# Reordering the pooling, merge, residual and embedding stages of one hybrid decoder layer

### Which function is being tuned?

```python
h = _rmsnorm(x, g_pre_mix)
u_pool, q, k, v, o_pre, i_pre, f_pre, gate_pre = jnp.split(h @ w_in, split_idx, axis=-1)
a, new_buf = _pool_mix(u_pool, pool_buf, start_pos, w_pool_grp, s_pool)   # window means 2, 4, 8, 16, then w_grp
hm, C, n, m = _mlstm(q, k, v, ig, lf, C0, n0, m0)                         # chunked recurrence, new states are outputs
bm = sigmoid(o_pre) * _rmsnorm(hm, g_head)
g_a, g_b = jnp.split(sigmoid(gate_pre), 2, axis=-1)
merged = g_a * (a @ w_pa) + g_b * (bm @ w_pb)
x = x + _rmsnorm(merged @ w_out, g_post_mix)
h2 = _rmsnorm(x, g_pre_ffn)
f = (silu(h2 @ w_gate) * (h2 @ w_up)) @ w_down                            # hidden width 5632
x = x + _rmsnorm(f, g_post_ffn)
x = x + sigmoid(x @ w_ple_gate) * (p @ w_ple)                             # per-layer embedding
```

### Which lines change?

- Pooling stage: VectorE takes two side steps before a window's waits and one inside it, where it took three before. SyncE sends two state outputs (CP) and nP of the second pair of heads after the third window's input load and not before the first.
- Merge: the gate `ga` and the product `ya` swap PSUM banks, and at the first unit the waits for the pooling stage stand behind the `ga` matmuls.
- Gate and up: ScalarE's and VectorE's last two residual steps and the sums behind them, all at unit 7, are spread over units 7, 8 and 9.
- Down: the residual steps of the chunk before are divided 2, 6, 6, 2 over units 12 to 15 (2, 5, 5, 4), the column sum is taken at `kc` 12 (20), and SyncE's last read-back stands between two quarters of the next load.
- Embedding: the residual steps of the third chunk start one unit later, at 1, 1, 2, 2, 2, 2, 2, 2, 1, 1 a unit; the sum that makes `y` is GpSimd's for the first 12 units.

```diff
@@ -136,8 +136,9 @@
 GU_FIRST = [min(i for i, u in enumerate(GU_SEQ) if u[1] == c) for c in range(3)]
 DN_SEQ = [(b, c) for b in range(12) for c in range(3)] + [(b, c) for c in range(3) for b in range(12, 16)]
 PL_SEQ = [(b, c) for c in range(3) for b in range(6)] + [(b, c) for b in range(6, 16) for c in range(3)]
-PL_POST = (1, 1, 2, 1, 2, 1, 2, 2, 1, 2, 1)
-DN_POST = ((0, 1), (2, 3, 4, 5, 6), (7, 8, 9, 10, 11), (12, 13, 14, 15))
+PL_POST = (1, 1, 2, 2, 2, 2, 2, 2, 1, 1)
+DN_POST = ((0, 1), (2, 3, 4, 5, 6, 7), (8, 9, 10, 11, 12, 13), (14, 15))
+PL_POOL = 12
 DN_KEPT = 12
 FBACK = ((0, 2), (2, 3), (3, 5), (5, 9), (9, 12))
 
@@ -870,15 +871,15 @@
         pe.wait_ge(*at("wmg%d" % (c % 2), c))
         for t0, n in ((0, 512), (512, 512), (1024, 64)):
             bb = (it % 2) * 4
-            pga, pgb, pya, pyb = (bank(bb + k, n) for k in range(4))
-            if it == 0:
-                pe.wait_ge(*at("pool_act", "bank", nu - 1))
-                pe.wait_ge(*at("sample_dve", 3, "bmT"))
+            pya, pgb, pga, pyb = (bank(bb + k, n) for k in range(4))
             if it >= 2:
                 pe.wait_ge(*at("merge_act", "a", it - 2))
             for kc in range(16):
                 ins = pe.matmul(pga, w[:, kc, :], L.hT[:, kc, HALO + t0:HALO + t0 + n], start=kc == 0, stop=kc == 15)
             ins.then_inc(*up("merge_pe", "ga", it))
+            if it == 0:
+                pe.wait_ge(*at("pool_act", "bank", nu - 1))
+                pe.wait_ge(*at("sample_dve", 3, "bmT"))
             if it >= 2:
                 pe.wait_ge(*at("merge_act", "b", it - 2))
             for kc in range(16):
@@ -920,8 +921,9 @@
                 pe.wait_ge(*at("merge_dve", "mg", 45 + c))
             if m == 0:
                 pe.wait_ge(*at("merge_act", "b", 46))
-            if m in (1, 2):
-                pe.wait_ge(*at("merge_dve", "ya", 45 + m))
+                pe.wait_ge(*at("merge_dve", "ya", 46))
+            if m == 2:
+                pe.wait_ge(*at("merge_dve", "ya", 47))
             if m >= 3:
                 pe.wait_ge(*at("out_act", "y", m - 3))
             pe.wait_ge(*at("wout%d" % q))
@@ -994,7 +996,7 @@
         if it >= 6:
             pe.wait_ge(*at("down_act", "f", it - 6))
         for kc in range(44):
-            if b == 12 and c > 0 and kc == 20:
+            if b == 12 and c > 0 and kc == 12:
                 norm3(c - 1)
             ins = pe.matmul(bank(it % 6, n), L.wdt[b % 4][:, kc, :], L.actc[c][:, kc, :], start=kc == 0, stop=kc == 43)
         ins.then_inc(*up("down_pe", "f", it))
@@ -1294,7 +1296,7 @@
                 act.wait_ge(*at("pool_pool", "psst", 1))
             if it >= 2:
                 act.wait_ge(*at("merge_dve", "mg", it - 2))
-            act.activation(L.sga[(it + 1) % 2][:, 0:n], bank(bb, n), AF.Sigmoid).then_inc(*up("merge_act", "a", it))
+            act.activation(L.sga[(it + 1) % 2][:, 0:n], bank(bb + 2, n), AF.Sigmoid).then_inc(*up("merge_act", "a", it))
             act.wait_ge(*at("merge_pe", "gb", it))
             act.activation(L.sgb[(it + 1) % 2][:, 0:n], bank(bb + 1, n), AF.Sigmoid).then_inc(*up("merge_act", "b", it))
             it += 1
@@ -1365,10 +1367,8 @@
         s_ = L.sil[it % 2][:, 0:n]
         act.wait_ge(*at("gu_dve", "gate", it))
         act.activation(s_, s_, AF.Silu).then_inc(*up("gu_act", it))
-        if 1 <= it < 8:
+        if 1 <= it < 9:
             residual(2, it - 1)
-            if it == 7:
-                residual(2, 7)
 
     def rsqrt3(c):
         dst = L.rs3[:, 0:CH[c][1]]
@@ -1416,14 +1416,14 @@
         n = CH[c][1]
         act.wait_ge(*at("ple_pe", it))
         if it >= 4:
-            act.wait_ge(*at("ple_dve", "y", it - 4))
+            act.wait_ge(*at("ple_dve" if it - 4 >= PL_POOL else "ple_pool", "y", it - 4))
         elif it < 2:
             act.wait_ge(*at("down_dve", "acc", 47))
         else:
             act.wait_ge(*at("fst%d" % (it - 2), it + 7))
         act.activation(L.sg[it % 4][:, 0:n], bank((it % 3) * 2, n), AF.Sigmoid).then_inc(*up("ple_act", it))
-        if 1 <= it < 12:
-            for _ in range(PL_POST[it - 1]):
+        if 2 <= it < 12:
+            for _ in range(PL_POST[it - 2]):
                 features(2, next(todo))
 
 
@@ -1804,6 +1804,8 @@
         g, j = c // 2, c % 2
         w = WINDOW[g]
         u, z, e = L.uT[g % 2][:, j, :], L.zT[g % 2][:, j, :], L.ext[g % 2]
+        side.tick()
+        side.tick()
         for t3 in range(3):
             dve.wait_ge(*at("pool_act", "bank", U_EVAC[3 * k + t3]))
         dve.wait_ge(*at("ext%d" % (g % 2), g))
@@ -1840,8 +1843,6 @@
 
     side.rate = 0.6
     for k, c in enumerate(U_ORDER):
-        for _ in range(3):
-            side.tick()
         window_means(k, c)
     side.rest()
 
@@ -1854,7 +1855,7 @@
             dve.wait_ge(*at("merge_act", "b", it))
             dve.tensor_tensor(sb, sb, bank(bb + 3, n), ALU.mult).then_inc(*up("merge_dve", "yb", it))
             dve.wait_ge(*at("merge_pe", "ya", it))
-            dve.tensor_tensor(sa, sa, bank(bb + 2, n), ALU.mult).then_inc(*up("merge_dve", "ya", it))
+            dve.tensor_tensor(sa, sa, bank(bb, n), ALU.mult).then_inc(*up("merge_dve", "ya", it))
             if it == 0:
                 dve.wait_ge(*at("pool_pool", "ppst", 1))
                 dve.wait_ge(*at("pool_pool", "psst", 1))
@@ -1985,15 +1986,13 @@
                 dve.wait_ge(*at(X1_OUT[16 + q], 2, q))
             dve.wait_ge(*at("out_act", "h2T", 2, 7))
         dve.tensor_tensor(L.actc[c][:, fc, :], s_, u_, ALU.mult).then_inc(*up("gu_dve", "act", it))
-        if 1 <= it < 8:
+        if 1 <= it < 9:
             residual(2, it - 1)
             if it >= 3:
                 add2(2, it - 2)
-            if it == 7:
-                residual(2, 7)
-                add2(2, 6)
-                add2(2, 7)
-                fold("acc2", L.acc2, 2)
+        if it == 9:
+            add2(2, 7)
+            fold("acc2", L.acc2, 2)
         if it >= 12:
             side.tick()
     side.rest()
@@ -2042,17 +2041,16 @@
     todo = iter(range(16))
     for it, (b, c) in enumerate(PL_SEQ):
         n = CH[c][1]
-        if 1 <= it < 12:
-            for _ in range(PL_POST[it - 1]):
+        if 2 <= it < 12:
+            for _ in range(PL_POST[it - 2]):
                 residual3(2, next(todo))
         s_, y_ = L.sg[it % 4][:, 0:n], L.yb[it % 6][:, 0:n]
         dve.wait_ge(*at("ple_act", it))
         dve.tensor_tensor(s_, s_, bank((it % 3) * 2 + 1, n), ALU.mult).then_inc(*up("ple_dve", "e", it))
-        dve.wait_ge(*at("ple_dve", "e", it))
-        if it >= 6:
+        if it >= PL_POOL:
+            dve.wait_ge(*at("ple_dve", "e", it))
             dve.wait_ge(*at("y%d" % (it % 6), it - 6))
-        dve.wait_ge(*at("down_dve", "x2", c, b))
-        dve.tensor_tensor(y_, s_, L.x2c[c][:, b, :], ALU.add).then_inc(*up("ple_dve", "y", it))
+            dve.tensor_tensor(y_, s_, L.x2c[c][:, b, :], ALU.add).then_inc(*up("ple_dve", "y", it))
 
 
 def pool_program(pool, L, S):
@@ -2309,6 +2307,14 @@
             pool.dma_start(out=L.pTt[i][:, :, 0:n], in_=L.pT_in[i].rearrange("p (a b) -> p a b", a=2)[:, :, 0:n]).then_inc(
                 *landed("pT%d" % i))
     for it, (b, c) in enumerate(PL_SEQ):
+        if it < PL_POOL:
+            n = CH[c][1]
+            pool.wait_ge(*at("ple_dve", "e", it))
+            if it >= 6:
+                pool.wait_ge(*at("y%d" % (it % 6), it - 6))
+            pool.wait_ge(*at("down_dve", "x2", c, b))
+            pool.tensor_tensor(L.yb[it % 6][:, 0:n], L.sg[it % 4][:, 0:n], L.x2c[c][:, b, :], ALU.add).then_inc(
+                *up("ple_pool", "y", it))
         if c == 2 and b + 6 < 16:
             pool.wait_ge(*at("ple_pe", it))
             ple_load(b + 6)
@@ -2355,6 +2361,12 @@
             yield
             yield
 
+    def state_out(h):
+        pair, hp = h // 2, h % 2
+        sp.wait_ge(*at("step_dve", pair, "C out", hp))
+        sp.dma_start(out=L.CP[h].rearrange("(dc p) e -> p dc e", p=128),
+                     in_=L.Zst[:, hp, :].rearrange("p (d e) -> p d e", d=2)).then_inc(*landed("CP%d" % hp, pair))
+
     def prompt(pair, side):
         sp.wait_ge(*at("proj_pe", pair, PROJ_LAST[10]))
         sp.dma_start(out=flat(L.gh), in_=L.g_head[:, pair * 1024:(pair + 1) * 1024].partition_broadcast(128).rearrange(
@@ -2362,10 +2374,8 @@
         for i in range(16):
             tt, hp = STEPS[i]
             h = pair * 2 + hp
-            if tt == 7:
-                sp.wait_ge(*at("step_dve", pair, "C out", hp))
-                sp.dma_start(out=L.CP[h].rearrange("(dc p) e -> p dc e", p=128),
-                             in_=L.Zst[:, hp, :].rearrange("p (d e) -> p d e", d=2)).then_inc(*landed("CP%d" % hp, pair))
+            if tt == 7 and pair == 0:
+                state_out(h)
             side.tick()
 
     side = Pace(samples(0), 0.75)
@@ -2376,8 +2386,6 @@
     side.rest()
     side = Pace(samples(1), 0.75)
     prompt(1, side)
-    sp.wait_ge(*at("step_dve", 1, "n out", 1))
```

(11 more changed lines are left out.)

### What did one profiled run look like?

One profiled execution on the slowest core, in us unless ns is written; L12 is line 12 of the kernel. 1 busy time (PEld: TensorE's weight loads), 2 busy tenths in 40 slices (PEclk: granted clock), 3 DMA queues, 4 the chain that ended last, 5 costly groups with the idle time before them and its releaser, 6 DMA issues.

```text
span 2428.5 us, 45649 instructions; the slowest of 8 cores (2418.6 to 2428.5 us)
## 1 busy us (share of the span) xinstructions
PE 2358.9 (97%) x18040; PEld 1488.2 (61%) x18175; DVE 892.6 (37%) x1774; ACT 511.8 (21%) x924; POOL 339.0 (14%) x613
## 2 busy tenths in 40 slices
PE   6999999999899999999999999999999999999999
PEld 5756875795454444445665666666666666666555
DVE  4542136215562111111366444444444410002653
ACT  5421025105322111111464100000000011112321
POOL 2010115214420000000010111111111111110110
PEclk9999999999999999999999999999999999999999
DMA  8431613991673444543476787888778654443873
GB/s 216 137 59 33 108 33 50 158 153 19 111 121 66 84 86 79 104 92 61 112 180 166 153 187 174 187 180 186 185 177 194 171 101 88 81 81 83 211 143 88
DMA packets 132867, 297.17 MB, mean 122 GB/s; under 512 B 13298, under 2 KB 46706, under 8 KB 127090
## 3 DMA queue, kind: packets, MB, share of 16 engines
q0 software_dynamic: 69808, 171.01, 42.3%
q1 hardware_dynamic: 56642, 112.05, 14.5%
q10 hardware_dynamic: 6208, 11.18, 1.2%
HBM read 400.98 MB, written 56.85 MB: 189 GB/s over the span
## 4 chain that ended last, share of the span: by engine, by line
PE 89%; DVE 4%; DMA 3%; issue 3%; ACT 1%; DVEq 0%; POOL 0%; SPq 0%; ACTq 0%; POOLq 0%
PE ps L964 25%; PE ps L999 11%; PE ps L698 5%; PE ps L885 5%; PE ps L880 5%; PE ps L892 5%; PE ps L930 4%; PE ps L754 4%; PE ps L1022 4%; PE ps L680 2%; PE ps L568 2%; PE ps L897 2%; PE ps L539 2%; PE ps L448 2%; PE ps L712 1%
## 5 line engine op out<-in xcount | busy, mean ns | idle before, releaser
L964 PE MATMUL ps<-big 128*128 128x368 bf16 (+1 forms) x4224 | 661.6, 317 | 3.5 <-DVE big L1980 3.5
L964 PEld LDWEIGHTS ps<-big 128*128 128x128 bf16 x4224 | 413.8, 98 | 248.7 <-issue 5.8
L999 PE MATMUL ps<-big 128*128 128x368 bf16 (+1 forms) x2112 | 324.9, 317 | 0.0
L999 PEld LDWEIGHTS ps<-big 128*128 128x128 bf16 x2112 | 206.6, 98 | 118.2 <-issue 0.4
L2266 POOL DMA_DIRECT2D big<-wgu_t x176 | 93.5, 545 | 646.6 <-PE ps L964 536.6
L1367 ACT ACTIVATE big<-big 128x352 f32<-128x352 f32 (+1 forms) x132 | 66.6, 504 | 555.2 <-DVE big L1978 555.2
L1980 DVE TENSOR_TENSOR big<-ps,big 128x352 f32<-128x352 f32 (+1 forms) x132 | 70.6, 535 | 218.8 <-PE ps L964 218.8
L1855 DVE TENSOR_TENSOR big<-big,ps 128x512 f32<-128x512 f32 (+1 forms) x48 | 25.5, 532 | 303.1 <-PE ps L892 303.1
L698 PE MATMUL ps<-big 128*128 128x128 bf16 (+1 forms) x2304 | 134.0, 219 | 0.3 <-issue 0.3
L698 PEld LDWEIGHTS ps<-big 128*128 128x128 bf16 (+1 forms) x2304 | 129.8, 99 | 2.5 <-issue 0.5
L1022 PE MATMUL ps<-big 128*128 128x368 bf16 (+1 forms) x768 | 127.9, 319 | 2.7 <-ACT big L1382 2.7
(11 more groups left out here) (300 smaller groups left out, 2585.9 us busy)
## 6 DMA issues: line engine op xcount, KB each, us to landing
big<-wgu_t POOLq DMA_DIRECT2D x176, 256.0 KB, 7.0
big<-sC SPq DMA_DIRECT2D x64, 512.0 KB, 5.8
CS<-big SPq DMA_DIRECT2D x64, 512.0 KB, 7.1
big<-wmg_t POOLq DMA_DIRECT2D x15, 1792.0 KB, 13.5
big<-wdn_t POOLq DMA_DIRECT2D x64, 352.0 KB, 7.3
big<-sC POOLq DMA_DIRECT2D x64, 256.0 KB, 7.2
big<-x SPq DMA_DIRECT2D x9, 1024.0 KB, 6.3
big<-wpg_t POOLq DMA_DIRECT2D x32, 288.0 KB, 8.4
```

Source lines behind the costliest of these rows:

```text
L964: ins = pe.matmul(bank(bb + half, n), w[:, 16 * half + kc, :], L.h2T[c][:, kc, :], start=kc == 0, stop=kc == 15)
L999: ins = pe.matmul(bank(it % 6, n), L.wdt[b % 4][:, kc, :], L.actc[c][:, kc, :], start=kc == 0, stop=kc == 43)
```

### How long did it take before?

| what | value |
|---|---|
| three timed executions | 2429.77, 2505.05, 2863.31 us |
| the profiled execution, its own time | 2430.05 us |
| its span on the slowest core (core 0) | 2428.5 us; the eight cores 2418.6 to 2428.5 us |
| TensorE busy | 2358.9 us, 97% of the span |
| VectorE, ScalarE, GpSimd busy | 892.6, 511.8, 339.0 us |
| TensorE in the chain that ended last | 89% |
| first spoolT load of the pooling stage, in that chain | 17.22 us, from 642.97 us |
| DMA share from 640 to 650 and from 650 to 660 us | 1.05 and 1.10 |
| load of x1s in that chain at the end of down | 12.16 us, from 2281.81 us |
| VectorE busy from 2295 to 2310 us | 13.17 of 15 us |
| last TensorE matmul to the end of the span | about 4 us, from 2424.34 us on other engines |

### Faster or slower?

The kernel now needs 0.52% less time.

The changed kernel took 2415.10 to 2419.24 us, median 2417.8 us over all executions, and the kernel before 2427.42 to 2433.82 us; here and below, executions in which the cores of a die were held at a lower clock are left out of ranges and ratios. The ratio is 0.9948, 95% interval 0.9936 to 0.9960, some 12.7 us of the 2433.8 that are the median of the kernel before. The profiled execution spans 2416.2 us on its slowest core, now core 7 (before: 2428.5 us on core 0; core 7 then took 2426.6).

What follows compares the result with a forecast made beforehand. TensorE was taken to bound the kernel, busy 2358.9 of 2428.5 us, so only idle and low-clock time could be regained. Gains of 12 + 3 + 2 + 5 + 1 = 23 us gave 2407 us, range 2396 to 2425.

Steps and rivals of the forecast that it cites:

- Pooling stage: Pooling stage: TensorE's 13.0 us wait behind the first window and 1.8 us at lower clock mostly go; 12 of 14.8 us counted.
- The clock: Pooling stage: the ten microseconds after the 13.0 us wait ran at mean clock 0.82, about 1.8 us lost, counted in the 14.8.
- two side steps of VectorE ahead of the wait: Pooling stage: with these and 1 MB of state output moved behind the loads, most of the 13.0 us wait should go.
- Gate and up: Gate and up: the 3.5 us wait behind the bunched residual steps should shrink to about 0.5, a gain of 3 us.
- Column sums: Column sums: TensorE waits 2.6 us for them; a gain of 2 us was counted.
- The embedding: Embedding, first twelve units: TensorE waits 2.9 us for VectorE and 2.7 for ScalarE; a gain of 5 us was counted.
- The merge's bank: Merge: its first bank costs 1.5 us; a gain of 1 us was counted.
- Sums on GpSimd: Embedding: about 0.92 us each at 368 columns, below the 2.8 us a unit takes TensorE, so they hold nothing back.
- The other side: Moved output collides with later loads and decode states, GpSimd's sums slow VectorE's residual steps; both waits return longer, about 2436 us.

### Why was the prediction right in direction and wrong in size?

The main cause of the measured 12.7 us: 1 MB of state output no longer stands ahead of the first window's input load on SyncE's queue. With that move alone in the kernel before, TensorE's wait behind the first window fell from a mean of 12.1 us over the eight cores to 2.1 and the kernel gained 6.6 us; with everything changed but that move undone, the wait was back at 12.3 us and the pooling stage at 92.2 us, against 93.1 before and 85.5 changed. The other half is read from the times of the stages, before and after; of its parts only the move of the embedding's sums was tested singly.

The prediction was 23 us faster, 2407 us; the time was 2417.8 us. It lay within the range of 2396 to 2425 us, the direction was right, and the gain about half. More than half of what is missing is missing in the pooling stage.

**Pooling stage, 12 us forecast; about 6.4 came (7.7 with the merge's bank, which is counted below).** This is the step that failed. The forecast took as gain the whole wait of 13.0 us and 1.8 us of matmuls at a lower clock behind it, 14.8 us, and took off 2.8 us because the output still has to leave. The runs showed, on the mean of the eight cores, four things in its place:

- The wait was 12.1 us; 13.0 was the slowest core's.
- 2.1 us of it stayed, on every core. VectorE's step for TensorE (L1670) stands behind the whole first window, and with the input early TensorE still waits for VectorE to work through that window, from 653.58 to 662.98 us on core 7.
- The waits for decode states (the loads `sC` that each unit of the decode sequences needs) rose by 2.8 us, from 2.4 to 5.2, and on core 7, now the slowest, from 2.5 to 7.5. The output now leaves within a microsecond of a decode state's load that TensorE needs, with weights in flight besides. Sending it later still, after the last window's load, took 1.8 of those 2.8 us back and 3.1 us off the stage.
- The clock gave nothing back. Against the usual step of the same matmul in the stage, its slow matmuls cost 4.2 us before and 4.5 after, where the forecast had 1.8 us less. So the waits of the stage fell by 8.5 us (12.1 + 2.4 + 1.3 before, 2.1 + 5.2 after), and the stage by only 7.7.

So 14.8 us less 0.9, 2.1, 2.8 and 2.6 (the 1.8 that did not come and 0.8 lost besides) leaves 6.4 us. The 2.8 us that was taken off is what the waits for decode states alone came to, by luck to the tenth, and nothing was set against the rest. The forecast also gave a wrong reason beside the right one. It counted on two side steps of VectorE ahead of the wait; three stood ahead of it before the change, and with three put back there the stage took 85.4 us against 85.5.

Where the clock is low now is seen on core 0 of the changed kernel, by stretch (busy us of each engine, granted clock, DMA share, GB/s):

```profile
670.00:680.00 10.00, 6.71 (x57) 4.12 (x55) 3.74 (x6) 1.40 (x3) 4.66 (x8) 0.98 1.07 210
680.00:690.00 10.00, 8.31 (x53) 4.84 (x54) 8.63 (x15) 3.84 (x7) 3.31 (x6) 0.67 1.10 194
```

The slow stretch has moved from 670 to 680 us (0.82 there before) to 680 to 690 us, after the new wait of 5.0 us, with a mean of 0.67.

The state output leaves on SyncE's queue and the decode states come on GpSimd's. The Trainium skill, "DMA: Bandwidth & Descriptors", section "Issuing engines are not separate DMA queues", says that transfers of all three issuing engines run on the same 16 DMA engines and interleave. The traces agree: moving a transfer of the one queue, from behind the third window's load to behind the last, changed the waits for the other's from a mean of 5.2 to 3.4 us.

**Gate and up, 3 us forecast; 2.3 came on the mean, 1.5 on the median core.** TensorE's wait of 3.5 us behind the bunched residual steps is gone. It was read on core 0 alone, the slowest one; core 2 had 2.4 us and the others 1.3 to 1.6. Nor is it core 0's in every execution: in the kernel before with the outputs moved, where these steps are as they were, it was 1.3 to 1.7 us on all eight cores, so the 1.5 us is the fairer figure. A wait shown on one core is not every core's, and the slowest core changes: core 7 is the slowest now, and it gained 10.4 us where core 0 gained 16.9.

**Column sums, 2 us forecast; about 1.2 came.** TensorE had waited for them twice, 1.3 us each time. In down the wait of 1.3 us is what it was, and the stage with it (327.1 and 327.2 us): the sums' matmul was moved ahead by about as much as its operand came earlier. Only the third chunk's wait at the start of the embedding went, from 1.3 to 0.2 us.

**The embedding, 5 us forecast; about 3.0 came beside that.** The wait for ScalarE's copies (2.5 us on the mean) went. The other did not: TensorE waited a mean of 3.2 us at the first line of a unit before and 3.5 us after, now for a different thing. The chain that ends on the wait, core 0 of the changed kernel (start us, us; L1018 is the first line of a unit):

```profile
2261.96 0.51 POOL big L2296
2262.47 23.52 DMA big<-wpg_t
2285.99 0.25 issue
2286.24 0.46 PE ps L1018 x2
```

The weights of the sixth unit (`wpg_t`) take 23.5 us to land, among 2.9 MB of `x1s` for VectorE, with the DMA engines' share at 1.04 in that time. All eight cores of the changed kernel start this unit 0.24 or 0.25 us after its weights have landed. On cores 3 and 7 the profile names a VectorE sum (L2049) instead, but the sum that the unit needs had ended at 2285.17 us on core 7, 5.7 us before the unit's start at 2290.85. Before the change TensorE was already waiting for these weights on four cores (0.2 to 1.6 us) and came to the unit only 0.9 to 3.3 us behind them on the others, held back by VectorE: on core 0 they landed at 2297.70 us and the unit started at 2298.57. The forecast took off the wait that was seen and did not ask what stood ready just behind it.

**The merge's bank, 1 us forecast; 1.3 came.** TensorE's wait of 1.2 to 1.5 us for the merge's first PSUM bank is there on all cores where the banks are as before and gone in every kernel with them swapped.

**Sums on GpSimd, forecast at 0.92 us each and to "hold nothing back".** They took 0.92 to 0.96 us alone and 1.06 to 1.12 us beside VectorE, so the estimate was near, and TensorE did not wait for them. They do hold VectorE back, which the next section but one shows.

**The other side.** The strongest way to a slower kernel, about 2436 us, was said to be that the moved output collides with later loads and decode states and GpSimd's sums slow VectorE. Both came, but small: the collision cost 2.8 us on the mean against the 10.0 us that the wait behind the first window gave back.

Added up, these terms give 14.2 us on the mean of the cores, and the whole span fell by 15.0; the 12.7 us of the kernel is less, since it goes by the slowest core, and core 7 had the longest waits for decode states.

### What carries over to other kernels?

Where an in-order stream waits for a load, look first at what stands ahead of that load on its queue; a large output that nobody waits for belongs where the DMA engines are idle (here from 710 to 730 us, where their share was 0.20 and 0.01 on core 7), not merely later. Behind the third window's load the two 512 KB outputs took 12.2 to 19.0 us to land; behind the last window's load, from 703 to 711 us, they took 3.2 to 5.3 us. Before counting a wait as gain, find the next operand of the same instruction and when it lands: the gain ends there. And read a wait on several cores before it is counted for the slowest of them.

### What did the runs show of the hardware?

**A GpSimd sum slows some VectorE instructions to twice their time.** Core 0 of the changed kernel, VectorE's timeline in the embedding:

```profile
2279.09 0.60 DVE L2020 SCALAR_TENSOR_TENSOR big<-big 128x368 f32<-128x368 f32 x1
2279.79 1.10 DVE L2022 TENSOR_TENSOR big<-big 128x368 f32<-128x368 f32 x1
2280.82 0.51 DVE L2049 TENSOR_TENSOR big<-big,ps 128x352 f32<-128x352 f32 x1
...
2283.64 0.54 DVE L2022 TENSOR_TENSOR big<-big 128x368 f32<-128x368 f32 x1
```

GpSimd's timeline in the same microseconds:

```profile
2279.38 1.11 POOL L2316 TENSOR_TENSOR big<-big 128x352 f32<-128x352 f32 x1 [2.68 <-DVE big L2049]
```

L2022, a sum of two SBUF operands, takes 0.54 us alone. Where a GpSimd sum is under way when it starts, it ends 0.40 us after that sum does, on every core: eight of the 16 instructions of L2022 in the embedding took 1.08 to 1.12 us, and one that started later in a GpSimd sum took 0.71. L2049, with one operand in PSUM, keeps its 0.51 to 0.53 us. With the sums on VectorE all 16 took 0.54 us. So each of the 12 sums taken off VectorE saved it 0.53 us, and nine of them cost it up to 0.58 us in return, which fits with the small worth of the move. The Trainium skill, "SBUF — State Buffer", section "Who interferes with whom", says that a VectorE instruction with two SBUF inputs contends with a GpSimd instruction that reads SBUF, and its section "Summary: rules for kernel authors" that the second one to issue is blocked until the first is done. This trace agrees for L2022 (1.10 us against 0.54), and for GpSimd's sums that start while L2020 runs (1.11 us against 0.92 alone), GpSimd's spans being rough.

**A short wait can cost nearly as much again.** After the wait of 2.09 us behind the first window, 16 matmuls took 4.33 us on core 7, and 2.65 us elsewhere in the stage: 1.7 us more, with the granted clock at a mean of 0.83 from 660 to 670 us, a mix of TensorE's 1.2 and 2.4 GHz. After the wait of 5.54 us the 12 matmuls that followed took 3.72 us, 2.46 elsewhere: 1.3 us more. The wait of 11.65 us before the change did not cost much more than these: 16 matmuls in 4.98 us, 2.3 us more. So shorter waits gave nothing back here: against the usual step of the same matmul, the slow ones of the pooling stage cost 4.2 us before and 4.5 after, on the mean of the eight cores.
